# A transposed copy of x and a finer split of the first four weight units at the start of a TensorE-bound kernel

## The diff under test

The host gives x a second time, transposed (`x_cols`, 1024 x 256, 1 MB). The sync queue brings it as x columns into `hn` seen as `x_T`: four loads of 128 KB, each ahead of one quarter (256 KB) of weight unit 0, and one of 512 KB ahead of unit 1. Units 1 to 3 come in halves. The loads of x by rows move behind unit 3, ahead of the constants. TensorE no longer transposes x; for the first column group `opening_unit` goes piece by piece, with both token tiles in each piece. High and low parts are signalled by column (`h_hi_cols`, `h_lo_cols`) and by piece (`w_hi_piece`, `w_lo_piece`). The low part of unit 0 is all VectorE's. The warm-up of one product behind the transposes is left out; the first three stay. The squares of x are written to another buffer, and run on ScalarE behind the rounding of unit 3. On VectorE the factor's last step stands ahead of the low part of unit 4 and no longer behind it.

```diff
@@ constants
-WARM_UP = (3, 1)
+WARM_UP = 3
+FIRST_PIECES = ([(k, k + 1) for k in range(4)], *([(0, 2), (2, 4)] for _ in range(3)))
+        x_T = hn.rearrange("p t d -> p (t d)").rearrange("p (k c) -> p k c", k=KC)
-        first_consts = [(ident[:], identity), (gcols[:], norm_cols)]
+        first_consts = [(gcols[:], norm_cols)]
@@ sync queue
-            sp.dma_start(x[:, 0, :], x_in[0:P, :]).then_inc(x_in_sem[0], 16)
+            def x_columns(i, a, z):
+                rows = x_cols[a * P:z * P, :].rearrange("(k p) n -> p k n", p=P)
+                sp.dma_start(x_T[:, a:z, :], rows).then_inc(x_cols_in[i], 16)
             for u in range(NU):
...
-                if u == 0:
-                    for k in range(0, 4, 2):
-                        sp.dma_start(into[:, k:k + 2, :], parts[0][:, k:k + 2, :]).then_inc(
-                            raw_in[0] if k else half_in, 16)
-                for part in parts if u else ():
+                if u < 4:
+                    for i, (a, z) in enumerate(FIRST_PIECES[u]):
+                        if u == 0:
+                            x_columns(i, i, i + 1)
+                        landed = piece_in[u][i] if i < len(FIRST_PIECES[u]) - 1 else raw_in[u]
+                        sp.dma_start(into[:, a:z, :], parts[0][:, a:z, :]).then_inc(landed, 16)
+                for part in parts if u >= 4 else ():
...
                 if u == 0:
-                    sp.dma_start(x[:, 1, :], x_in[P:2 * P, :]).then_inc(x_in_sem[1], 16)
+                    x_columns(4, 4, KC)
+                if u == 3:
+                    for t in range(NT):
+                        sp.dma_start(x[:, t, :], x_in[t * P:(t + 1) * P, :]).then_inc(x_in_sem[t], 16)
                 if u == 3:
                     for to, src in consts:
                         sp.dma_start(to, src).then_inc(const_in, 16)
@@ ScalarE, first_norm
+                for i in range(4):
+                    high_piece(0, i)
                 act.wait_ge(first_in, N_FIRST)
...
+                act.wait_ge(x_cols_in[4], 16)
+                for i in range(2):
+                    for k in (4 + 2 * i, 5 + 2 * i):
+                        act.activation(h_hi[:, k, :], x_T[:, k, :], ACT.Copy, scale=scale[:, k:k + 1]).then_inc(
+                            *S.inc("h_hi_second", k))
+                        S.same("h_hi_cols", (k,), "h_hi_second", (k,))
+                    high_piece(1, i)
+                for u in (2, 3):
+                    for i in range(2):
+                        high_piece(u, i)
+                    S.same("w_hi_ready", (u,), "w_hi_piece", (u, 1))
+                done[0] = 4
                 act.wait_ge(*S.at("stat_filled"))
                 for t in range(NT):
                     act.wait_ge(x_in_sem[t], 16)
-                    act.activation(hn[:, t, :], x[:, t, :], ACT.Square, accum_out=st(t)).then_inc(
+                    act.activation(squares_at[:, t, :], x[:, t, :], ACT.Square, accum_out=st(t)).then_inc(
                         *S.inc("squares_ready", "a0", t))
-                    fill(2 + t)
                 fill(4)
@@ VectorE, first_norm
+                for k in range(4):
+                    dve.wait_ge(x_cols_in[k], 16)
+                    dve.tensor_scalar(h_hi[:, k, :], x_T[:, k, :], scale[:, k:k + 1], None, ALU.mult).then_inc(
+                        *S.inc("h_hi_first", k))
+                    S.same("h_hi_cols", (k,), "h_hi_first", (k,))
+                    low_cols(k)
+                    low_piece(0, k)
+                for i in range(2):
+                    low_cols(4 + 2 * i)
+                    low_cols(5 + 2 * i)
+                    low_piece(1, i)
...
                 dve.tensor_scalar(st(0, NT), st(0, NT), 1.0 / D, EPS, ALU.mult, ALU.add).then_inc(
                     *S.inc("mean_ready", "a0"))
-                lows(4)
                 dve.wait_ge(*S.at("rsqrt_ready", "a0"))
                 dve.tensor_scalar(st(2, NT), st(0, NT), 0.5, None, ALU.mult).then_inc(*S.inc("half_root_ready"))
+                lows(4)
                 fill(3)
@@ TensorE
+            def opening_unit(u, b):
+                wh = w_hi[:, u, :].rearrange("p (k n) -> p k n", k=4)
+                wl = w_lo[:, u, :].rearrange("p (k n) -> p k n", k=4)
+                for i, (a, z) in enumerate(FIRST_PIECES[u]):
+                    pe.wait_ge(*S.at("w_hi_piece", u, i))
+                    for k in range(a, z):
+                        pe.wait_ge(*S.at("h_hi_cols", 4 * u + k))
+                        for t in range(NT):
+                            pe.matmul(bank(b + t), h_hi[:, 4 * u + k, t * P:(t + 1) * P], wh[:, k, :],
+                                      start=u == 0 and k == 0, stop=False)
+                    for k in range(a, z):
+                        pe.wait_ge(*S.at("h_lo_cols", 4 * u + k))
+                        for t in range(NT):
+                            pe.matmul(bank(b + t), h_lo[:, 4 * u + k, t * P:(t + 1) * P], wh[:, k, :], start=False,
+                                      stop=False)
+                    pe.wait_ge(*S.at("w_lo_piece", u, i))
+                    for k in range(a, z):
+                        for t in range(NT):
+                            ends = u == 1 and k == 3
+                            ins = pe.matmul(bank(b + t), h_hi[:, 4 * u + k, t * P:(t + 1) * P], wl[:, k, :],
+                                            start=False, stop=ends)
...
-            warm_up(WARM_UP[0])
-            pe.wait_ge(first_in, N_FIRST)
+            warm_up(WARM_UP)
...
-                if layer == 0:
-                    norm_T(name, 0)
-                    warm_up(WARM_UP[1])
...
-                    if s == 0 and not layer:
-                        norm_T(name, 1)
+                    pass
```

More of the change, by code:

```diff
@@ L198, in column_fill, with program @@
     return {0: 2 * (s // 4) + 2, 1: 2 * (s // 4) + 3}.get(s % 4)
-def program(nc, known, x_in, w_in, w_out, ffn_in, ffn_out, pool_w, w_kv, w_q, w_o, ada_w, kv_ada_w,
+def program(nc, known, x_in, x_cols, w_in, w_out, ffn_in, ffn_out, pool_w, w_kv, w_q, w_o, ada_w, kv_ada_w,
             norm_cols, ada_b_cols, c_cols, na_bias, t5_bias, lam_rows, sub_cols, qk_rows,
@@ L346, in program @@
         stores = [name for steps in ROW_STORES.values() for name in steps.values()]
-        half_in = ctx.enter_context(nc.semaphore("first_half_loaded"))
+        x_cols_in = [ctx.enter_context(nc.semaphore(f"x_cols_loaded{i}")) for i in range(5)]
+        piece_in = [[ctx.enter_context(nc.semaphore(f"piece_loaded{u}_{i}")) for i in range(len(pieces) - 1)]
+                    for u, pieces in enumerate(FIRST_PIECES)]
+        ident_in = ctx.enter_context(nc.semaphore("identity_loaded"))
         first_in = ctx.enter_context(nc.semaphore("first_constants_loaded"))
@@ L399, in program @@
         pool_units |= {first["o"] + k for k in POOL_O}
-        shared_units = {first["in", 0], first["kv"] + 1, first["up", 1, 1] + 1, first["up", 1, 1] + 2, first["q"] + 1, first["q"] + 3}
+        shared_units = {first["kv"] + 1, first["up", 1, 1] + 1, first["up", 1, 1] + 2, first["q"] + 1, first["q"] + 3}
         assert not pool_units & shared_units
@@ L541, in low_first @@
                 if u in shared_units:
-                    pool.wait_ge(*S.at("w_hi_ready", u) if u else S.at("first_hi_ready"))
+                    pool.wait_ge(*S.at("w_hi_ready", u))
                     for c in range(0, shared_at(u), LOW_PIECE):
@@ L599, in _ @@
                 if layer == 0:
-                    low_first(0)
                     rsqrt(0, NT, "a0")
@@ L771, in _ @@
                 act.dma_start(into, src).then_inc(first_in, 16)
+            act.dma_start(ident[:], identity).then_inc(ident_in, 16)
             act.wait_ge(*S.at("minus_half_ready"))
@@ L832, in first_norm, with high_piece @@
                 scale, _ = norm_cols_of("a0")
[L833 to L839, removed]
-                act.wait_ge(first_in, N_FIRST)
[L841 to L848, removed]
+                squares_at = pr1.rearrange("p w t k -> p (w t k)").rearrange("p (t d) -> p t d", t=NT)
+                def high_piece(u, i):
+                    a, z = FIRST_PIECES[u][i]
+                    act.wait_ge(piece_in[u][i] if i < len(FIRST_PIECES[u]) - 1 else raw_in[u], 16)
+                    act.activation(w_hi[:, u, a * 512:z * 512], raw[:, u, a * 512:z * 512], ACT.Copy).then_inc(
+                        *S.inc("w_hi_piece", u, i))
+                for i in range(4):
+                    high_piece(0, i)
+                act.wait_ge(first_in, N_FIRST)
+                act.wait_ge(x_cols_in[4], 16)
[10 more added lines that the diff above has]
+                done[0] = 4
                 act.wait_ge(*S.at("stat_filled"))
@@ L1152, in fold_columns @@
                 every = ident.rearrange("p (q r) -> p r q", r=QUAD)
+                dve.wait_ge(ident_in, 16)
                 for q in range(P // QUAD):
@@ L1335, in first_norm @@
                 scale, _ = norm_cols_of("a0")
```

(53 more changed lines are left out.)

## What the kernel has to compute

```python
def rmsnorm(x, g, eps=NORM_EPS):
    xf = x.astype(jnp.float32)
    y = xf * lax.rsqrt(jnp.mean(xf * xf, axis=-1, keepdims=True) + eps)
    return (y * g.astype(jnp.float32)).astype(x.dtype)

def first_block(x, norm_g, w_in, ...):
    b, s, _ = x.shape
    for l in range(DEPTH):
        h = rmsnorm(x, norm_g[l])
        proj = h @ w_in[l]           # 1024 x 4096
        q_a, k_a, v_a, g_a = ...     # four slices of 512 columns of proj
        q_b, k_b, v_b, g_b = ...     # the other four
        out_a = neighborhood_attention(q_a, k_a, v_a, na_rpb[l])
        out_b = diff_attention(q_b, k_b, v_b, t5_table, lam, lam_init, subln_g[l])
        y = jnp.concatenate([out_a * silu(g_a), out_b * silu(g_b)], axis=-1)
        x = x + y @ w_out[l]
    return rmsnorm(x, final_g)
# second_block: two layers of gated feed-forward, pooling or attention, and again feed-forward
```

## Baseline

| | |
|---|---|
| time, median of 3 runs | 1177.51 us (1176.9 to 1177.7) |
| the profiled execution's own time | 1176.33 us |
| its span | 1174.5 us |
| TensorE busy | 1153.2 us (98%) |
| VectorE, ScalarE, GpSimd busy | 71%, 49%, 48% |
| first warm-up products (L2123) | from 1.45 us, 4.96 us long |
| first weight product (L1903) | at 7.71 us |
| DMA rate from 3.0 to 6.5 us, 6.5 to 11.4 us, 33.3 to 59.0 us | 376, 398, 349 GB/s |
| granted TensorE clock, 0 to 120 us | 1.00 |
| chain that ended last | PE 81%, DVE 8%, ACT 5%, issue 3%, others 1% each or less |

### Profiler output for the unedited kernel

How to read it: one execution, slowest core, us unless ns; L and a number is a source line. 1 busy time by engine, 2 the same in 40 slices (tenths; PEclk the granted TensorE clock), 3 DMA queues, 4 the chain that set the end, 5 groups by cost and what they waited for, 6 DMA issues and landing times.

```text
span 1174.5 us, 15187 instructions
## 1 busy us (share of the span) xinstructions
PE 1153.2 (98%) x5640; PEld 944.9 (80%) x5640; DVE 836.9 (71%) x1179; ACT 581.2 (49%) x764; POOL 566.4 (48%) x417
## 2 busy tenths in 40 slices
PE   9999999999999999899999999999999999999998
PEld 6777787877788878788887888888888887888887
DVE  6897578966897797778779667797793666644423
ACT  5557564676543442644343277443442756443440
POOL 1366324585454452744535228755351553545360
PEclk9999999999999999999999999999999999999999
DMA  9976479746799987569898668798874534876550
GB/s 350 356 277 225 128 252 332 276 162 225 237 370 318 367 325 278 185 216 348 273 338 313 225 231 283 251 346 297 323 276 143 196 116 161 268 246 199 201 197 36
DMA packets 183832, 297.91 MB, mean 254 GB/s; under 512 B 8464, under 2 KB 102352, under 8 KB 183760
## 3 DMA queue, kind: packets, MB, share of 16 engines
q1 hardware_dynamic: 177696, 284.82, 70.0%
q10 hardware_dynamic: 6064, 12.14, 3.2%
HBM read 294.79 MB, written 2.13 MB: 253 GB/s over the span
## 4 chain that ended last, share of the span: by engine, by line
PE 81%; DVE 8%; ACT 5%; issue 3%; POOL 1%; SPq 1%; DMA 1%; ACTq 0%; DVEq 0%
PE ps L1903 25%; PE ps L1916 25%; PE ps L1908 24%; PE ps L2196 2%; ACT w_hi L665 1%; PE ps L1996 1%; DVE w_lo L1232 1%; DVE ps L1216 1%; POOL stat L525 1%; DMA raw<-w_in 1%; PE ps L2053 1%; POOL w_lo L534 1%; SPq L492 1%; PE ps L2042 1%; DVE ps L1328 1%
## 5 line engine op out<-in xcount | busy, mean ns | idle before, releaser
L534 POOL TENSOR_TENSOR w_lo<-raw,w_hi 128x512 fp32r<-128x512 f32 x348 | 488.8, 1437 | 415.1 <-ACT w_hi L665 415.1
L665 ACT ACTIVATE w_hi<-raw 128x2048 fp32r<-128x2048 f32 x188 | 354.8, 1910 | 100.8 <-PE ps L1916 64.7
L1903 PE MATMUL ps<-w_hi,h_hi 128*128 128x512 f32 x1120 | 309.9, 398 | 1.1 <-issue 0.8
L1916 PE MATMUL ps<-w_lo,h_hi 128*128 128x512 f32 x1120 | 301.5, 391 | 1.6 <-DVE w_lo L1232 0.9
L1908 PE MATMUL ps<-w_hi,h_lo 128*128 128x512 f32 x1120 | 300.1, 390 | 0.0
L1232 DVE TENSOR_TENSOR w_lo<-raw,w_hi 128x2048 fp32r<-128x2048 f32 x96 | 227.0, 2370 | 98.3 <-ACT w_hi L665 95.9
L1916 PEld LDWEIGHTS ps<-w_lo,h_hi 128*128 128x128 f32 x1120 | 209.2, 188 | 49.7 <-DVE w_lo L1232 3.3
L1908 PEld LDWEIGHTS ps<-w_hi,h_lo 128*128 128x128 f32 x1120 | 210.2, 188 | 45.2 <-DVE h_lo L1292 0.2
L1903 PEld LDWEIGHTS ps<-w_hi,h_hi 128*128 128x128 f32 x1120 | 203.2, 188 | 44.7 <-issue 5.5
L1216 DVE SCALAR_TENSOR_TENSOR ps<-ada_raw,ccol,ps 128x512 f32<-128x512 f32 x240 | 181.0, 754 | 8.5 <-DMA ada_raw<-ada_w 1.8
L966 ACT ACTIVATE hn<-ps 128x512 f32<-128x512 f32 x44 | 26.3, 598 | 158.3 <-PE ps L1916 158.3
(11 more groups left out here) (208 smaller groups left out, 959.8 us busy)
## 6 DMA issues: line engine op xcount, KB each, us to landing
raw<-ffn_in SPq DMA_DIRECT2D x176, 512.0 KB, 5.8
ada_raw<-ada_w SPq DMA_DIRECT2D x144, 512.0 KB, 7.2
raw<-ffn_out SPq DMA_DIRECT2D x44, 1024.0 KB, 6.5
raw<-w_in SPq DMA_DIRECT2D x31, 1024.0 KB, 8.3
raw<-w_out SPq DMA_DIRECT2D x8, 1024.0 KB, 5.0
ada_raw<-kv_ada_w SPq DMA_DIRECT2D x16, 512.0 KB, 7.8
raw<-w_kv SPq DMA_DIRECT2D x8, 1024.0 KB, 5.9
raw<-w_q SPq DMA_DIRECT2D x4, 1024.0 KB, 5.0
```

Source lines behind the costliest of these rows:

```text
L534: ins = pool.tensor_tensor(w_lo[:, u % RAW, piece], raw[:, u % RAW, piece], w_hi[:, u % RING, piece].bitcast(F32), ALU.subtract)
L665: act.activation(w_hi[:, u % RING, :], raw[:, u % RAW, :], ACT.Copy).then_inc(*S.inc("w_hi_ready", u))
L1903: pe.matmul(bank(b), hi[:, k_in_lhs + k, tok], wh[:, k, c * 512:(c + 1) * 512], start=start and k == 0, stop=False)
L1916: ins = pe.matmul(bank(b), hi[:, k_in_lhs + k, tok], wl[:, k, c * 512:(c + 1) * 512], start=False, stop=stop and k == nk - 1)
```

## Measured

The edit cost 0.55% of the run time.

The changed kernel takes 1183.49 us (median of 4 runs, 1182.88 to 1184.08) against 1177.26 us before: 6.23 us slower, a ratio of 1.0055 with a 95% interval of 1.0044 to 1.0067. The profiled execution took 1184.08 us, with a span of 1182.3 us.

The account below looks back on a forecast made before the run. The chain from unit 4's landing to the first evacuation was taken to bound the start: 1177.5 + 2.8 (additional copy's bytes) - 0.1 (later idle time) = 1180.2 us, range 1178.2 to 1181.9 us.

Parts of the forecast that it names:

- The direction and the chain: First transposes wait for unit 4's landing, its parts, constants, exponentials and evacuation; extra bytes delay this; slower given 0.56.
- the work behind the transposes: TensorE's work after the first transposes, almost without gaps, was said to move by 2.7 us.
- a wait of about 6 us at the transposes: TensorE, done earlier, waits about 6 us until the first column group's transposes start near 32.2 us.
- 2.8 us for the late landing: Unit 4's landing waits for the additional 1.05 MB copy of x: 2.8 us at 379 GB/s.
- The strongest way to the other side: Small loads fill the queues' start better, unit 4 is not held: 1177.3 us, no change; within 0.2% given 0.38.
- The gain of the opening: Without sixteen transposes of x, TensorE's products ahead of the first transposes end near 25.8 us, some 3.6 us earlier.

## Afterwards

### Why the prediction missed

**The direction and the chain held.** The forecast said that the start of the products would gain, that the first transposes would still wait for the chain from the landing of weight unit 4 through its two parts, the constants and the evacuation, and that the extra bytes ahead of unit 4 would lengthen that chain. It put the wait at about 6 us; it was 6.5 us. The kernel went from 1177.26 to 1183.49 us, and its chain is that one. With the high and low part of unit 4 ordered behind the evacuation, the first transposes started at 26.86 us and not at 33.34 us.

**The main cause.** The kernel is 6.2 us slower because weight unit 4 lands 3.9 us later (25.76 us, before 21.84 us), which holds TensorE's first transposes back by 3.85 us, and because TensorE, having stood still for 6.5 us, then works at half the granted clock until 38.5 us, which costs 2.4 us more. 3.85 + 2.38 = 6.23 us. This is the gap at 38.66 us between two profiled executions; that it equals the difference of the medians to the hundredth is chance, as these two executions end 7.8 us apart. The kernel before, with nothing but one unused load of 1 MB ahead of unit 4, took 1182.77 us, 5.5 us more than without it (runs from 1180.8 to 1184.3 us).

**The step that failed: the work behind the transposes, which was said to move by the 2.7 us of the later start alone.** The prediction itself named a wait of about 6 us at the transposes, but gave it no cost beyond the later start. The profile shows 0.51 of the clock from 31.5 to 38.5 us, and the transposes and two groups of products in it took 5.3 us and not 2.9. With 27 useless products in the stall, the clock stayed at 1.00, those pieces took 2.94 us, and the kernel took 1181.61 us, 1.9 us less. This term, 2.4 us, was missing from the sum. Its size is not fixed: in a variant that differed only in the row length of one load, behind a stall of the same 6.5 us, the clock fell earlier within the stall and those pieces took 4.3 us. The Trainium skill, "TensorE: Matmul & The Clock Gate", section "What's actually happening", says that activity releases the array's clock and that an idle array goes back to half; the traces here agree, with 0.50 behind the stalls of 6.5 and 3.2 us, and 1.00 where TensorE was kept busy.

**The term that was too small: 2.8 us for the late landing.** It measured 3.9 us. With the row loads of x left out (the bytes of before, columns first and in pieces) unit 4 landed at 23.32 us: 2.4 us are the second copy's bytes, close to the forecast, and 1.5 us remain without them. The split is rough, since the landing moved by 1.1 us between two executions with the same loads, and one unused megabyte in the kernel before delayed it by 3.3 us. The queues carried 307 and 353 GB/s from 3.0 to 6.5 and from 6.5 to 11.4 us, where they had carried 376 and 398. The prediction took the rate of the full queues for a start that was now made of 128 and 256 KB loads. Which property of these loads does it stays open: longer rows for half of the columns changed nothing beyond the spread (26.26 us against 25.76 and 26.84 us for the short rows). With the landing and the clock the sum comes out: the forecast of 1180.2 us was 3.3 us short, of which 2.4 us are the clock and 1.15 us the later transposes, less 0.24 us by which the median of before was lower than the one it started from. The Trainium skill, "DMA: Bandwidth & Descriptors", section "Bandwidth", has smaller transfers reach a lower rate than transfers of 1 MB; the early stretches agree in direction.

**The strongest way to the other side did not happen.** It supposed that small loads fill the start of the queues better. They filled it worse (307 and 353 GB/s in the two early stretches, before 376 and 398).

**The gain of the opening is real, and no variant that was tried kept it.** TensorE's products ahead of the transposes ended 2.6 us earlier (a gain of 3.6 us was forecast; the products began at 5.14 us, but those of unit 1 could start only at 12.97 us, behind a wait of 1.5 us). With the parts of unit 4 behind the evacuation the kernel still took 1181.20 us, and with one copy of x as well 1178.37 us, 1.1 us above before. In both, TensorE's second transposes wait about 2 us for VectorE to empty a bank, behind unit 4's low part, a fold and four products for the condition vectors, and the first attention output waits 3.5 and 2.4 us (before 0.7 us), for a copy on ScalarE that comes 2.8 and 1.2 us later than before the change; behind this wait the clock is half for some 3.5 us. At 58 us the first of the two kernels was level with the kernel before and the second 0.5 us ahead of it; near 100 us they were 3.9 and 2.5 us behind. VectorE's and ScalarE's work did not move forward with TensorE's start, and so the gain was lost at the waits for them.

### What to carry to other kernels

When the first work of an engine is made earlier, follow the next two or three things that it will wait for, and see whether they move too; here the first one waited for the load queues, and the bytes that paid for the early start stood ahead of it. Count an idle stretch of TensorE of some microseconds twice, once by its length and once by the half clock behind it, and look at the granted clock of the stretch after it: here waits of 2.4, 3.2, 3.5, 4.0 and 6.5 us came with half clock, waits of 1.5 and 1.9 us did not, and of the waits of 2.3 us some did and some did not. Where the load queues are full, a second layout of the same data costs time at the waits behind it: 1.05 MB delayed the next unit by 2.4 us in the new opening and by 3.3 us in the old one.

### What the hardware showed that was not expected

- A standstill of 3.2 us (kernel before with one more load) was followed by about 3.5 us at half clock, and one of 2.4 us (one copy of x, unit 4 behind the evacuation) by about as much; around the end of one of 6.5 us it lasted 7 us, from 31.5 to 38.5 us. In the longer stall, from 26.8 to 33.3 us, the clock was still 1.00 from 28.0 to 31.5 us and fell some 1.7 us before the stall ended; it came back after about 5 us of work. With longer rows for half of the columns it fell 4 us before the end of a stall of 6.5 us and came back after about 3 us of work.
- One wait of 2.27 us, near 490 us, is in all eight traces; in seven of them half clock follows it, and in the trace of the kernel before it does not. A wait of 2.33 us at 36.2 us, in the changed kernel with unit 4 behind the evacuation, had none behind it. So the same length of wait went either way.
- The landing of the same load after the same instructions differed by 1.1 us between two executions (25.76 and 26.84 us), which is as much as the whole range of the kernel before (1176.4 to 1177.5 us). The kernel with the unused load ranged over 3.5 us (1180.8 to 1184.3 us); that the landing makes this range is not shown.
